# Two weight slots among the modulation's tiles, another order of landing places for the tail, and two of eight slots of the second projection unsplit

### What does this kernel compute?

```python
mod = silu(c) @ ada_w + ada_b                      # shift, scale, gate
h = rms_norm(x, norm_w) * (1 + scale) + shift
z = h @ w_in                                       # A: q|k|v, gate, beta, decay; B: q, k, v, gate; two merge gates
o_a = gated_delta_rule(silu(conv(qkv_a))) * silu(gate_a)
o_b = band_attention(rms(q_b), rms(k_b), v_b) * silu(gate_b)
merged = sigmoid(m_a) * (o_a @ w_proj_a) + sigmoid(m_b) * (o_b @ w_proj_b)
y = x + gate * (merged @ w_out)
```

### What was edited?

Three things change. The unit slots of head 0 are ordered so that slots 0 and 1 are the first slots of k and of v; both are loaded and computed among the modulation's tiles (behind tiles 49 and 54), and `EARLY` goes from 8 to 10. The tail's landing places are put in another order: ten of the `H` buffer, the six raw places in the order in which the last value slots used them, four others, then the last six of the `H` buffer. And of every eight slots of the second projection, the sixth and the eighth are taken whole in float32, for which ScalarE copies the attention's output of these heads once more.

```diff
+LATE_FIRST = 10
         if h == 0:
-            units.insert(2, units.pop(4))
-        for i, slot in enumerate(mixed(units, fill, [2] * 8 + [1] * 4)):
+            units.insert(1, units.pop(4))
+        for i, slot in enumerate(mixed(units, fill, [2] * 8 + [1] * 4 if h else [0, 0, 6] + [2] * 5 + [1] * 4)):
-EARLY, EARLY_MORE = 8, 10
+EARLY, EARLY_MORE = 10, 12
+IN_ADA = {49: 0, 54: 1}
-           "tail": (*range(IN_H, LANDINGS), *range(RAW), 6, 7, 10, 11)}
+LAST_RAW = [LAND_IN["kv"][(at - VALUES_FROM) % 10] for at in range(WINDOW_END - 9, WINDOW_END + 1)]
+LAND_IN["tail"] = (*range(IN_H, IN_H + LATE_FIRST), *(r for r in LAST_RAW if r < RAW), 6, 7, 10, 11, *range(IN_H + LATE_FIRST, LANDINGS))
+WHOLE_B = (5, 7)
-SPLIT = [n >= EARLY and slot[0] != "gate" and not (slot[0] == "out" and slot[2] in WHOLE) for n, slot in enumerate(SLOTS)]
+SPLIT = [n >= EARLY and slot[0] != "gate" and not (slot[0] == "out" and slot[2] in WHOLE) and not (slot[0] == "proj_b" and slot[2] in WHOLE_B) for n, slot in enumerate(SLOTS)]
-    for k in range(LATE_LANDINGS):
+    for k in range(LATE_FIRST):
         n = WINDOW_END + 1 + k
         order.remove(n)
+        o_whole = late_raw[:, 12:16, 0, 0:P]
                     sp.wait_ge(s["ada_used"], m - ADA_RING + 1)
+                if m in IN_ADA:
+                    load(IN_ADA[m])
             for n in LOAD_ORDER:
-                load(n)
+                if n not in IN_ADA.values():
+                    load(n)
                     act.wait_ge(s["otb_ps"], h + 1)
+                    if h in WHOLE_B:
+                        act.copy(o_whole[:, h - 4, :], ps[:, TRN, 0:P])
-            def unit(n, h, u, c, quarter):
+            def unit(n, h, u, c, quarter, blocks=None):
-                if quarter == 0 and c == 0:
+                if (quarter == 0 or blocks) and c == 0:
-                        pe.wait_ge(s["ada_row"], 8)
+                        pe.wait_ge(s["ada_row"], 6)
-                blocks = range(4) if WIDTH[n] == 1 else [quarter]
+                blocks = blocks or (range(4) if WIDTH[n] == 1 else [quarter])
 # proj_b
+                if not SPLIT[n]:
+                    x = landing(n)
+                    out = bank(PROJ_BANK[j % 2])
+                    if len(x.shape) == 3:
+                        out = out.rearrange("p (h n) -> p h n", h=2)
+                    mm(out, o_whole[:, k - 4, :], x, start=False, stop=k == HEADS - 1).then_inc(s["used"], 1)
+                    return
 # behind each modulation tile m
+                if m in IN_ADA:
+                    n = IN_ADA[m]
+                    pe.wait_ge(*arrival(n))
+                    unit(n, *SLOTS[n][1:], WIDTH[n] - 1, blocks=range(WIDTH[n]))
 # the slots
-                if kind == "gate":
+                if kind == "gate" or n in IN_ADA.values():
```

More of the change, by code:

```diff
@@ L127 @@
 LAND_IN = {"heads": (*range(RAW), 8, 9, 11), "middle": range(RAW), "kv": (*IN_VALUES, *((VALUES_FROM + r) % RAW for r in range(RAW))),
-           "tail": (*range(IN_H, LANDINGS), *range(RAW), 6, 7, 10, 11)}
+           }
+LAST_RAW = [LAND_IN["kv"][(at - VALUES_FROM) % 10] for at in range(WINDOW_END - 9, WINDOW_END + 1)]
+LAND_IN["tail"] = (*range(IN_H, IN_H + LATE_FIRST), *(r for r in LAST_RAW if r < RAW), 6, 7, 10, 11, *range(IN_H + LATE_FIRST, LANDINGS))
 ADA_ROUNDS = [0] * RAW + [len(range(r, len(ADA), ADA_RING)) for r in range(ADA_RING)] + [0] * (LANDINGS - RAW - ADA_RING)
```

### What does the profiler show before the change?

The page is one execution under the profiler, slowest core; times in us unless marked ns, Lnnn a source line. Parts: engine busy times, 40 slices in busy tenths (PEclk is TensorE's granted clock), DMA queues, the critical chain, the costliest instruction groups (busy, mean ns, idle before and its releaser), DMA issues.

```text
span 1019.9 us, 17036 instructions; the slowest of 8 cores (997.1 to 1019.9 us)
## 1 busy us (share of the span) xinstructions
PE 922.7 (90%) x6419; PEld 665.0 (65%) x6419; DVE 557.2 (55%) x963; ACT 432.9 (42%) x947; POOL 559.8 (55%) x509
## 2 busy tenths in 40 slices
PE   1687789899999999999999999999889999999987
PEld 0122136677777777877777786678667887777644
DVE  1013354665656656575665748633773537638744
ACT  1232124535354553544554355633333433446643
POOL 2001235866668676675857667835773347635332
PEclk9979999899999999999999999999999999999999
DMA  9999965654656464565545456845877577549997
GB/s 226 295 329 291 334 192 158 165 170 122 184 166 174 133 180 144 148 190 158 173 143 155 141 170 180 239 132 167 219 208 211 190 218 221 140 139 271 292 279 237
DMA packets 146821, 200.98 MB, mean 197 GB/s; under 512 B 11293, under 2 KB 82198, under 8 KB 146100
## 3 DMA queue, kind: packets, MB, share of 16 engines
q1 hardware_dynamic: 138240, 184.59, 61.2%
q10 hardware_dynamic: 8052, 14.66, 4.9%
q0 software_dynamic: 448, 0.65, 0.7%
HBM read 197.20 MB, written 2.66 MB: 196 GB/s over the span
## 4 chain that ended last, share of the span: by engine, by line
PE 60%; DMA 17%; DVE 10%; POOL 6%; issue 4%; ACT 3%; SPq 0%; ACTq 0%; DVEq 0%; POOLq 0%
PE ps L1901 26%; PE ps L1929 15%; DMA wide_raw<-in_ada_w 10%; PE ps L1648 4%; DMA late_raw<-in_w_out 3%; POOL wlo L615 3%; PE ps L1590 3%; PE ps L1894 2%; DVE wlo L615 2%; PE ps L1719 1%; PE ps L1706 1%; PE ps L1924 1%; PE ps L1921 1%; DMA qB<-in_w_out 1%; DVE H L615 1%
## 5 line engine op out<-in xcount | busy, mean ns | idle before, releaser
L1901 PE MATMUL ps<-whi,H 128*128 128x512 f32 x872 | 320.2, 417 | 16.3 <-POOL wlo L615 9.6
L615 POOL TENSOR_TENSOR wlo<-raw,whi 128x512 fp32r<-128x512 f32 x144 | 206.1, 1441 | 118.9 <-ACT whi L608 118.6
L1901 PEld LDWEIGHTS ps<-whi,H 128*128 128x128 f32 x872 | 165.2, 189 | 66.2 <-POOL wlo L615 17.0
L608 ACT ACTIVATE whi<-raw 128x512 fp32r<-128x512 f32 x231 | 142.0, 631 | 121.4 <-PE ps L1901 69.2
L1901 PE MATMUL ps<-wlo,H 128*128 128x512 f32 x436 | 172.0, 394 | 0.0
L1929 PE MATMUL ps<-H,whi 128*128 128x512 f32 x344 | 114.2, 413 | 0.0
L615 DVE TENSOR_TENSOR wlo<-raw,whi 128x512 fp32r<-128x512 f32 x87 | 78.9, 908 | 55.8 <-ACT whi L608 55.4
L1894 PE MATMUL ps<-wide_raw,cz 128*32 128x512 f32 x256 | 68.9, 669 | 40.8 <-DMA wide_raw<-in_ada_w 38.3
L1901 PEld LDWEIGHTS ps<-wlo,H 128*128 128x128 f32 x436 | 83.0, 190 | 16.2 <-issue 4.1
L1557 POOL TENSOR_TENSOR H<-xT,H 128x512 fp32r<-128x512 f32 x12 | 17.7, 1487 | 122.8 <-ACT H L912 122.8
L615 POOL TENSOR_TENSOR Ol<-raw,Oh 128x512 fp32r<-128x512 f32 x46 | 66.6, 1453 | 29.8 <-ACT Oh L608 29.8
(11 more groups left out here) (342 smaller groups left out, 1837.2 us busy)
## 6 DMA issues: line engine op xcount, KB each, us to landing
raw<-in_w_in SPq DMA_DIRECT2D x286, 256.0 KB, 4.4
wide_raw<-in_ada_w SPq DMA_DIRECT2D x64, 512.0 KB, 12.2
late_raw<-in_w_out SPq DMA_DIRECT2D x40, 256.0 KB, 8.9
gB<-in_w_in SPq DMA_DIRECT2D x34, 256.0 KB, 3.6
qB<-in_w_in SPq DMA_DIRECT2D x32, 256.0 KB, 3.1
vB<-in_w_in SPq DMA_DIRECT2D x32, 256.0 KB, 4.9
gB<-in_ada_w SPq DMA_DIRECT2D x30, 256.0 KB, 3.1
raw<-in_ada_w SPq DMA_DIRECT2D x22, 256.0 KB, 4.9
```

Source lines behind the costliest of these rows:

```text
L608: act.activation(for_split(part(n, 0), n), for_split(landing(n), n), ACT.Copy).then_inc(s["hi"], 1)
L615: eng.tensor_tensor(for_split(part(n, 1), n), for_split(landing(n), n), for_split(part(n, 0), n).bitcast(F32), ALU.subtract).then_inc(s[se ...
L1901: ins = mm(out, x, part(n, low), start=first and m == 0, stop=final and m == 2)
```

### How long did it take before?

| quantity | value |
|---|---|
| time, three runs | 1015.0, 1017.97, 1017.97 us (median 1017.97) |
| the profiled execution's own time | 1021.65 us |
| its span, slowest core | 1019.9 us (cores 997.1 to 1019.9) |
| TensorE busy | 922.7 us (90%) |
| VectorE, GpSimd, ScalarE busy | 557.2, 559.8, 432.9 us |
| read from device memory | 197.20 MB, 196 GB/s over the span |
| modulation tiles (`wide_raw`) on the chain that ended last | 10% of the span |
| `late_raw<-in_w_out` on that chain | 3% |

### What did the forecast say?

The prediction took TensorE to bound the middle and transfers to bound both ends; about 3 us at the front and 5 us at the tail made 8 us off 1018, so 1010 us, range 1003 to 1016 us.

### What happened to the run time?

The kernel now needs 2.9% more time.

The changed kernel takes 1047.87 us (median of four runs, 1042.23 to 1049.55) against 1017.46 us (median of four, 1015.0 to 1017.97): 1.0294 times as long, 95% interval 1.0252 to 1.0336. The forecast was 1010 us.

What follows compares the result with a forecast made beforehand.

Steps and rivals of the forecast that it cites:

- TensorE bounds the middle: Between the kernel's two ends: TensorE sets the time there, and the change acts only at the ends; no gain or loss counted.
- The front, about 3 us: At the modulation: two unit slots move into TensorE's spare time; 7 to 8 us saved, less costs, gives about 3 us.
- wait for h: Behind the modulation: matmuls needing all of h start sooner and may wait for its last low parts; 2 us allowed.
- 1.8 forecast: In the modulation: two 0.26 MB slots arriving ahead of its last tiles put those off by about 1.8 us.
- The tail, 5 us: At the transfer-bound end: about ten loads brought forward, worth near 9 us, of which 5 us is expected.
- The way to the other side, 1020 us: Early matmuls wait for h; ScalarE and VectorE hold the second projection; only added costs remain: 1020 us; slower 0.06.

### Why was the prediction wrong?

The forecast was 1010 us, 8 us less than before; measured were 30 us more. The main cause is one that it did not name: a counter decides which low parts VectorE computes and which GpSimd, and taking two more slots unsplit at the start moved that choice by two slots in every head and behind them. VectorE's low parts then stood in front of the state updates of the delta rule, and TensorE waited for the state. With nothing but this choice moved, the kernel before took 1058.15 us (1.033 times); with the choice put back, the whole change took 1016.99 us (0.9962 times). That is a gain of about 4 us (1 to 7 by its interval), so without the main cause too the forecast of 8 us was probably too large.

- **"TensorE bounds the middle", taken as untouched: the step that failed.** The forecast summed the two ends and put the middle at nothing. The diff does not edit the middle, but `SPLIT` feeds the counter of `low_turns`. VectorE's low parts came to stand in front of state updates of the delta rule. From 240 to 600 us TensorE waited for the state 15.1 us in place of 4.1 us, and its granted clock there fell from 1.00 to 0.98. The heads took 468.3 us in place of 444.3, and the values and attention 286.2 in place of 277.9. TensorE was indeed 97% busy there before, but it already waited up to 0.5 us for a state update, so the rule had little slack, and low parts of 0.7 to 1.8 us at a wrong place of VectorE's queue were enough.
- **How much of it is single collisions.** Exchanging one pair of q slots in each head of the changed kernel between VectorE and GpSimd gave back 13.3 of the 24.0 us in the heads, with the clock back at 1.00 (1035.83 us in all). Exchanging the second pair too gave 4.9 us more (1028.55 us). The last 6.6 us in the heads (450.1 against 443.5 us with the whole choice put back) hang on k, v and own slots together; the 7 to 8 us behind the heads come back only with the whole choice. Which slots do that was not tried.
- **The front, about 3 us (two slots moved into the modulation): the terms that were measured came out, the net is within noise.** Behind the modulation 4.9 us were saved (34.7 to 29.8 us up to head 0's convolution), with a 2.10 us wait for h, as allowed. The modulation itself ended on average at 135.7 us in the four profiles that have the two units in it and at 133.6 us in the three that have not: 2.1 us, 1.8 forecast. These means differ by more than that from profile to profile, so the net of 2.8 us is no closer than a few us. Two kernels that differ in the front alone, the whole change with the choice put back (1016.99 us) and the kernel before with the tail's part alone (1018.16 us), lie 1.2 us apart, less than their noise.
- **The tail, 5 us: the mechanism was right, the size too large.** The raw places were loaded 2.1 us ahead of the attention's last exponential and not 15.5 us behind it, and with the tail's part alone the transfers left the slowest core's chain. In the changed kernel one wait of 12.0 us for a weight of the output stayed on the chain, from 1013.00 us. The gain was 1.8 us on die 0 and 3.0 us on die 1 in the changed kernel's profile, where the tail kept its clock. With the tail's part alone the cores of die 1 were 3.1 us faster than the kernel before beside them, and those of die 0, which had 0.81 of the clock from 961 to 993 us and no idle time left, 1.0 us, within noise. The time is that of the slowest core, so that kernel took 1018.16 us, 0.9976 (0.9944 to 1.0008).
- **The way to the other side, 1020 us, was not what happened.** It looked for the loss in the early matmuls and the second projection, the places the diff edits. The range (1003 to 1016 us) had nothing in it for code that the diff only feeds.

In "TensorE: Matmul & The Clock Gate", section "Seeing it yourself", the Trainium skill tells of a current limiter that takes a whole die to 13/16 of the clock (0.8125) under dense matmuls. The 0.81 on all four cores of die 0 agrees with it; it is neither of the two usual levels. The 1.00 beside it does not follow from the rule, and the measurement decides: die 1 was busy 29.9 to 31.5 of the same 32 us, and in the changed kernel's own profile all eight cores have 1.00 from 960 to 1025 us, busy 59.7 to 65.0 of 65 us. The denser tail is not needed for the lower clock of die 0: the kernel before with VectorE's slots moved had 0.86 to 0.90 there without it, and the kernel before itself, in 19 runs beside, had a mean clock on die 0 of 0.962 to 0.977, against 0.988 in its own profile. What sets it is not shown. The two halves of the tail's part, order and unsplit slots, were not tried apart.

### What carries over to other kernels?

If work is dealt out to engines by a running counter, any edit of the list ahead of it deals the whole rest anew: hold the counter's start (or tie the choice to the slot, not to its number) before a change is judged. Compare, engine by engine, which instructions stand ahead of the recurrence's steps, also in stages that the diff does not touch. What a transfer-bound stage gives is to be read die by die, beside the granted clock and against a kernel before that was run at the same time, as the slowest core sets the time.

### What did the runs show of the hardware?

- The same subtraction of 128x512 on VectorE takes 0.68 us at least and up to 1.82 us. At 442.39 us it began while GpSimd was in one of three subtractions (441.88 to 446.51) and took 1.75 us. The section "SBUF: two separate sides" of the Trainium skill's page "SBUF — State Buffer" has VectorE and GpSimd exclude each other on a port pair for a whole instruction when VectorE reads two operands of SBUF; the trace agrees in rough size, since GpSimd's first subtraction took 1.71 us and so ended 1.2 us behind 442.39, and the excess over 0.68 us is 1.07 us.
- A wait can cost twice: behind a wait of 2.14 us, matmuls started 0.42 us apart and not 0.24, and the granted clock of the next 3.6 us was 0.53. With the longest wait for the state at 1.1 us (and that for Tm still at 1.7 us) in place of 2.2 us, the granted clock of the heads' stretch (240 to 600 us) rose from 0.98 to 1.00, by estimate worth about as much (6.7 us) as the idle time saved (7.5 us).
- With transfers brought forward, 306 GB/s were moved in a stretch of 16 us that had 157, with TensorE busy for all of both.
- On one die the granted clock was 0.81 for 32 us on all four cores while the other die had 1.00 at nearly the same load (32.0 and 29.9 to 31.5 busy us).
